# The squares of the first RMS norm, summed ahead of TensorE, in the opening of an encoder layer's input projection

**Trace summary.** The page is one execution under the profiler, slowest core; times in us unless marked ns, Lnnn a source line. Parts: engine busy times, 40 slices in busy tenths (PEclk is TensorE's granted clock), DMA queues, the critical chain, the costliest instruction groups (busy, mean ns, idle before and its releaser), DMA issues. The chain is left out here.

```text
span 888.1 us, 20634 instructions; the slowest of 8 cores (874.2 to 888.1 us)
## 1 busy us (share of the span) xinstructions
PE 805.7 (91%) x8582; PEld 728.0 (82%) x8582; DVE 518.4 (58%) x987; ACT 396.4 (45%) x768; POOL 198.6 (22%) x396
## 2 busy tenths in 40 slices
PE   5899997999968998899999897999897999999995
PEld 4799997998845556777777686899896999999994
DVE  5834467477676407776644333366777766666443
ACT  4422433253354144567444344575345544444431
POOL 4411122113260151555545440000002000000001
PEclk9999988899989999999999998999898999999998
DMA  6422514143320121222211123235462555666541
GB/s 161 136 73 82 188 49 149 49 146 110 120 88 24 39 60 34 68 67 59 52 37 35 34 75 126 73 102 184 143 191 95 177 181 183 180 183 191 184 147 48
DMA packets 58392, 95.94 MB, mean 108 GB/s; under 512 B 27542, under 2 KB 34422, under 8 KB 58172
## 3 DMA queue, kind: packets, MB, share of 16 engines
q1 hardware_dynamic: 57916, 93.56, 35.2%
q0 software_dynamic: 384, 1.07, 0.5%
HBM read 81.35 MB, written 12.47 MB: 106 GB/s over the span
## 5 line engine op out<-in xcount | busy, mean ns | idle before, releaser
L87 PE MATMUL pr_u_ps<-pr_h_hi,pr_whi 128*128 128x258 f32 x456 | 137.0, 300 | 5.2 <-DVE pr_wlo L1243 4.5
L87 PE MATMUL fi_b<-en_h_hi,en_whi 128*128 128x256 f32 x448 | 129.8, 290 | 6.5 <-DVE en_h_lo L2688 5.5
L87 PE MATMUL pr_u_ps<-pr_h_lo,pr_whi 128*128 128x258 f32 x456 | 132.1, 290 | 0.0
L87 PE MATMUL pr_u_ps<-pr_h_hi,pr_wlo 128*128 128x258 f32 x456 | 132.0, 290 | 0.0
L197 DVE TENSOR_TENSOR en_wlo<-spare,en_whi 128x1024 fp32r<-128x1024 f32 (+1 forms) x100 | 119.3, 1197 | 16.6 <-ACT en_whi L192 13.4
L87 PE MATMUL fi_b<-en_h_hi,en_wlo 128*128 128x256 f32 x448 | 128.2, 286 | 0.0
L87 PE MATMUL fi_b<-en_h_lo,en_whi 128*128 128x256 f32 x448 | 128.1, 286 | 0.0
L192 ACT ACTIVATE en_whi<-spare 128x1024 fp32r<-128x1024 f32 (+1 forms) x100 | 103.0, 1031 | 23.1 <-PE fi_b L87 23.0
L87 PEld LDWEIGHTS pr_u_ps<-pr_h_hi,pr_whi 128*128 128x128 f32 x456 | 90.2, 198 | 8.0 <-DVE pr_wlo L1243 4.2
L87 PEld LDWEIGHTS fi_b<-en_h_hi,en_whi 128*128 128x128 f32 x448 | 87.2, 195 | 7.7 <-issue 6.9
L87 PEld LDWEIGHTS pr_u_ps<-pr_h_hi,pr_wlo 128*128 128x128 f32 x456 | 89.9, 197 | 0.7 <-issue 0.5
(11 more groups left out here) (350 smaller groups left out, 1867.9 us busy)
## 6 DMA issues: line engine op xcount, KB each, us to landing
spare<-w_rest SPq DMA_DIRECT2D x92, 512.0 KB, 3.8
pr_w<-w_in SPq DMA_DIRECT2D x21, 512.0 KB, 4.6
uT<-branches SPq DMA_DIRECT2D x9, 512.0 KB, 2.9
pp_work<-xT SPq DMA_DIRECT2D x16, 258.0 KB, 3.9
blocks_a<-rf_abk SPq DMA_DIRECT2D x12, 256.0 KB, 2.1
spare<-w_rest SPq DMA_DIRECT2D x8, 384.0 KB, 3.8
blocks_a<-rw_abk SPq DMA_DIRECT2D x8, 256.0 KB, 2.5
rf_abk<-uT SPq DMA_DIRECT2D x13, 128.0 KB, 2.4
```

The source lines that it names most:

```text
L87: mm = pe.matmul(out, w[a](k), x[b](k), start=start and k == 0 and part == 0, stop=stop and k == kt - 1 and part == 2)
```

**Starting point.**

| what | value |
|---|---|
| median of 3 runs | 888.79 us (885.6 to 898.63) |
| profiled execution | 890.13 us, span of its slowest core 888.1 us |
| spans of the 8 cores | 874.2 to 888.1 us, granted clock 0.970 to 0.959 of full speed |
| PE busy in the span | 805.7 us (91%) |
| DVE / ACT / POOL busy | 518.4 / 396.4 / 198.6 us (58% / 45% / 22%) |
| core 7, 0 to 10 us | PE busy 1.17 us, DVE 0.79, ACT 2.35, POOL 1.52 |
| core 7, 10 to 20 us | PE busy 8.71 us, DVE 10.00, ACT 8.50, POOL 6.56 |
| core 7, 35 to 40 us | PE busy 3.34 us, DVE 3.03, ACT 1.88, POOL 1.04 |
| core 7, 50 to 55 us | PE busy 5.00 us, DVE 0.43, ACT 0.34, POOL 0.00 |

**Computes.**

```python
def rms_norm(x, g, eps=NORM_EPS):
    xf = x.astype(jnp.float32)
    y = xf * lax.rsqrt(jnp.mean(xf * xf, axis=-1, keepdims=True) + eps)
    return (y * g.astype(jnp.float32)).astype(x.dtype)
...
h = rms_norm(x, ln_mix_pre)
u = h @ w_in
attn = axial_gqa_attention(u[..., OFF_Q:OFF_K], u[..., OFF_K:OFF_V], u[..., OFF_V:OFF_R], q_gain, k_gain)
z = centred_shift_mix(u[..., OFF_R:OFF_GATE].astype(jnp.float32), shift_mu.astype(jnp.float32))
rw = rwkv7_bidirectional(z, w0, w_up, a0, a_up, g_up, k_k, k_a, r_k, lnx_w, lnx_b).astype(dt)
gates = jax.nn.sigmoid(u[..., OFF_GATE:IN_COLS].astype(jnp.float32)).reshape(b, n, N_BRANCH, D_MODEL)
```

**Modification.** The squares of a group are made by two engines, POOL for the quarters 0 and 1, ScalarE for 2 and 3, and POOL adds the four pieces up, slice on slice, so that TensorE sums two slices over the partitions and not eight. TensorE takes up the first block's product slice by slice, as each low part is done, and the sums of the group stand behind its product. ScalarE takes the root of group g after the high parts of group g + 1, that of the last group after the second block's weights are split. VectorE's reciprocals move from between the groups to just before the scaling of the first block's products. Squares and totals lie in five pieces of memory of their own.

```diff
@@ -1012,15 +1012,14 @@
         z_s = br_s[:, :, :].rearrange("p (i g) n -> p i g n", i=2)
         t_s = gt_s
 
-        RING = 3
-        sq_s = z_s[:, :, :, :].rearrange("p i g n -> p (i g n)")[:, 0:RING * QK * HALO].rearrange(
-            "p (r k n) -> p r k n", r=RING, k=QK)
+        piece_of = lambda tile, i: tile[:, i * QK * HALO:(i + 1) * QK * HALO].rearrange("p (k n) -> p k n", k=QK)
         u_ps = [a.ps(f"u_ps{i}") for i in range(BANKS)]
 
         const.branches, const.gates, const.projected = br_s, gt_s, uT
         ones_in, const_in, par_ready = sem("ones_in"), sem("const_in"), sem("par_ready")
         par_in, x_in = sem("par_in"), [sem(f"x_in{i}") for i in range(QUARTERS)]
-        squares, sums, stds, rstds = sem("squares"), sem("sums"), sem("stds"), sem("rstds")
+        squares, squares_act, added, sums, stds, rstds = (
+            sem(m) for m in ("squares", "squares_act", "added", "sums", "stds", "rstds"))
         h_hi_ready, h_lo_ready, mu_ready = sem("h_hi_ready"), sem("h_lo_ready"), sem("mu_ready")
         w_loaded = [sem(f"w_loaded{i}") for i in range(2)]
         w_hi_ready, w_lo_ready = sem("w_hi_ready"), sem("w_lo_ready")
@@ -1062,6 +1061,9 @@
                           const, scaled, at, uT, wd_s, ad_s, None, wait_lora, wait_stored)
 
         x_s = pre.work[:, 0:KD * HALO].rearrange("p (i k n) -> p i k n", i=QUARTERS, k=QK)
+        sq_s = [piece_of(pre.work[:, KD * HALO:], i) for i in range(4)] + [piece_of(z_s.rearrange("p i g n -> p (i g n)"), 0)]
+        sum_s, sq_s = sq_s[0:2], sq_s[2:5]
+        ADDS = 3
 
 
         START, BESIDE = products_to(B_RV[0]) + NB, 9
@@ -1125,7 +1127,10 @@
 
                         if g:
                             sp.wait_ge(h_lo_ready, KD * (g - 1) + QK * (i + 1))
-                            sp.wait_ge(squares, QUARTERS * (g - 1) + i + 1)
+                            if i < 2:
+                                sp.wait_ge(squares, 2 * (g - 1) + i + 1)
+                            else:
+                                sp.wait_ge(squares_act, 2 * (g - 1) + i - 1)
                         sp.dma_start(x_s[:, i, :, :], at["xT"][g][:, i * QK:(i + 1) * QK, :]).then_inc(x_in[i], 16)
                     if g == 0:
                         load(0)
@@ -1162,12 +1167,20 @@
                                 .then_inc(neighbours, 1)
 
                 for g in range(NB):
-                    for i in range(QUARTERS):
-                        n = g * QUARTERS + i
+                    total = sum_s[g % 2]
+                    if g >= 2:
+                        pool.wait_ge(sums, g - 1)
+                    for i in range(2):
                         pool.wait_ge(x_in[i], 16 * (g + 1))
-                        if n >= RING:
-                            pool.wait_ge(sums, n - RING + 1)
-                        pool.tensor_tensor(sq_s[:, n % RING, :, :], x_s[:, i, :, :], x_s[:, i, :, :], ALU.mult).then_inc(squares, 1)
+                        if g:
+                            pool.wait_ge(added, ADDS * g)
+                        pool.tensor_tensor(sq_s[0] if i else total, x_s[:, i, :, :], x_s[:, i, :, :], ALU.mult).then_inc(squares, 1)
+                    pool.wait_ge(squares, 2 * (g + 1))
+                    for i in range(ADDS):
+                        if i:
+                            pool.wait_ge(squares_act, 2 * g + i)
+                            pool.wait_ge(added, ADDS * g + i)
+                        pool.tensor_tensor(total, total, sq_s[i], ALU.add).then_inc(added, 1)
                 def step(what, *w):
                     if what == "opening":
                         pool.wait_ge(w_lo_ready, NB_IN)
@@ -1194,6 +1207,8 @@
 
                 def end(b, g):
 
+                    if (b, g) == (0, 0):
+                        root(NB - 1)
                     if g < NB - 1:
                         return
                     if b == NB_IN - 2:
@@ -1214,6 +1229,12 @@
                         act.wait_ge(mixed, b + 1)
                         act.activation(wd_s, wd_s, ACT.Tanh).then_inc(tanh_done, 1)
 
+                def root(g):
+
+                    act.wait_ge(sums, g + 1)
+                    act.activation(rms[:, g, :], pre.PR[:, g % 2 * 512:g % 2 * 512 + HALO], ACT.Sqrt, scale=1.0 / D,
+                                   bias=eps_s[:, :]).then_inc(stds, 1)
+
                 act.wait_ge(mu_ready, 1)
                 for g in range(NB):
                     for i in range(QUARTERS):
@@ -1221,11 +1242,14 @@
                         for k in range(i * QK, (i + 1) * QK):
                             act.activation(h_hi[:, k, g, :], x_s[:, i, k % QK, :], ACT.Copy, scale=ln_s[:, k:k + 1])\
                                 .then_inc(h_hi_ready, 1)
+                        if i >= 2:
+                            if g:
+                                act.wait_ge(added, ADDS * (g - 1) + i)
+                            act.activation(sq_s[i - 1], x_s[:, i, :, :], ACT.Square).then_inc(squares_act, 1)
                         if g == 0 and i == QUARTERS - 1:
                             split(0)
-                    act.wait_ge(sums, QUARTERS * (g + 1))
-                    act.activation(rms[:, g, :], pre.PR[:, g % 2 * 512:g % 2 * 512 + HALO], ACT.Sqrt, scale=1.0 / D,
-                                   bias=eps_s[:, :]).then_inc(stds, 1)
+                    if g:
+                        root(g - 1)
                 def step(what, u):
                     if what == "square":
                         act.wait_ge(mixed, (B_K if u == 0 else max(B_Q)) + 1)
@@ -1255,6 +1279,8 @@
                         dve.wait_ge(mixed, b - 1)
                         dve.wait_ge(middles, b - 1)
                     if b == 0:
+                        dve.wait_ge(stds, g + 1)
+                        dve.reciprocal(rms[:, g, :], rms[:, g, :]).then_inc(rstds, 1)
                         dve.wait_ge(rstds, g + 1)
                     dve.tensor_tensor(u_s[b % 2][:, g, :], u_ps[n % BANKS][:, 0:HALO], rms[:, g, :], ALU.mult)\
                         .then_inc(u_scaled, 1)
@@ -1285,8 +1311,6 @@
                             .then_inc(h_lo_ready, 1)
                     if g == 0:
                         split(0)
-                    dve.wait_ge(stds, g + 1)
-                    dve.reciprocal(rms[:, g, :], rms[:, g, :]).then_inc(rstds, 1)
                 dve.wait_ge(const_in, const.LOADED)
                 dve.tensor_scalar(const.rkh[:, :], const.par[:, R_K, :], 0.5, None, ALU.mult)
                 dve.tensor_scalar(const.halves[:, :, :], const.par[:, :, :], 0.5, None, ALU.mult).then_inc(const.halved, 1)
@@ -1305,28 +1329,32 @@
             @block.tensor
             def _(pe):
                 def sum_squares(g):
-                    for n in range(g * QUARTERS, (g + 1) * QUARTERS):
-                        pe.wait_ge(squares, n + 1)
-                        if g >= 2:
-                            pe.wait_ge(stds, g - 1)
-                        for k in range(QK):
-                            mm = pe.matmul(pre.PR[:, g % 2 * 512:g % 2 * 512 + HALO], const.ones[:, :], sq_s[:, n % RING, k, :],
-                                           start=n % QUARTERS == 0 and k == 0, stop=n % QUARTERS == QUARTERS - 1 and k == QK - 1)
-                        mm.then_inc(sums, 1)
+                    pe.wait_ge(added, ADDS * (g + 1))
+                    if g >= 2:
+                        pe.wait_ge(stds, g - 1)
+                    for k in range(QK):
+                        mm = pe.matmul(pre.PR[:, g % 2 * 512:g % 2 * 512 + HALO], const.ones[:, :], sum_s[g % 2][:, k, :],
+                                       start=k == 0, stop=k == QK - 1)
+                    mm.then_inc(sums, 1)
 
                 def begin(b, g):
                     n = at_product[b, g]
-                    if b == 0:
-
-                        sum_squares(g)
-                        pe.wait_ge(h_lo_ready, KD * (g + 1))
                     if g == first(b):
                         pe.wait_ge(w_lo_ready, b + 1)
                     if n >= BANKS:
                         pe.wait_ge(u_scaled, n - BANKS + 1)
-                    product(pe, u_ps[n % BANKS][:, 0:HALO],
-                            (lambda k: w_hi[b % 2][:, k, :], lambda k: w_lo[b % 2][:, k, :]),
-                            (lambda k: h_hi[:, k, g, :], lambda k: h_lo[:, k, g, :]), KD).then_inc(product_done, 1)
+                    w = (lambda k: w_hi[b % 2][:, k, :], lambda k: w_lo[b % 2][:, k, :])
+                    h = (lambda k: h_hi[:, k, g, :], lambda k: h_lo[:, k, g, :])
+                    if b:
+                        product(pe, u_ps[n % BANKS][:, 0:HALO], w, h, KD).then_inc(product_done, 1)
+                        return
+
+                    for k in range(KD):
+                        pe.wait_ge(h_lo_ready, KD * g + k + 1)
+                        mm = product(pe, u_ps[n % BANKS][:, 0:HALO], [lambda _, w=w, k=k: w(k) for w in w],
```

(3 more changed lines are left out.)

**After the run.** About level: a run takes 0.4% more time than it did.

Over 20 executions of each kernel the one after takes 894.12 us as a median, the one before 889.9; the ratio is 1.004, 95% interval 1.0025 to 1.0054. It is slower by 0.4%, where 882 us, 0.8% less than before, were forecast. In the profiled execution the cores span 877.8 to 891.8 us.

What follows compares the result with a forecast made beforehand. The second block's start was to count, with VectorE pacing the opening: 16.3 us, three groups of 5.7 to 6.2, 1.2 for its low part and 0.3 to 0.6 waits give near 36 us, 6.8 earlier; 888.8 becomes 882, range 876 to 889.

Steps and rivals of the forecast that it cites:

- What bounds the opening: Opening before the second block of weights: VectorE's 5.22 us low parts and 1.77 us reciprocal, PE nearly as full, 6.9 us a group.
- The price of a low part: Opening's groups: 0.42 us with POOL idle, 0.65 beside it, so 5.7 us a group, 6.2 where x's reload is the loop.
- POOL's operations at 1.08 us each: Opening's groups after the change: POOL does five operations a group, each of 1.08 us.
- The first weights ready at 16.3 us: Start of the opening: the first low parts of weights end near 16.3 us, as before.
- TensorE no longer the limit: Opening: twelve of sixteen passes leave PE, 2.7 us a group and 10.9 in all, so PE stops being the limit.
- Late reciprocals fit beside the second block: Beside PE's 11.5 us block: four reciprocals and four scalings take about 9 us, and five banks give room.
- What is gained or lost in the opening passes to the end unchanged: Behind the opening: PE-bound work should keep the second block's 6.8 us gain, so 888.8 becomes 882.
- The strongest way to the other side: Opening: POOL stretches a group to 7.5 us, sums hold PE, reciprocals hold banks; second block at 44 us, kernel 890.

**Why the prediction was wrong.**

The main cause: in the opening VectorE's low parts and POOL's operations both read SBUF at the same time and get in each other's way, and the change gives POOL twelve additions for the eight squares that it takes away. The 32 low parts kept VectorE busy for 21.0 us on the mean of the cores before and for 29.1 after. Those 8.1 us use up the 7 us of reciprocals (four of 1.76 us) that had moved out of the way, and the low part of the second block's weights started 1.2 us later (41.5 for 40.3 us), where the forecast had the block 6.8 us earlier. With POOL's additions left out of the kernel after, the low parts took 16.8 us, the second block came at 36.7 us and the kernel took 0.9959 of before. That is where the forecast gain went. That the kernel is even 0.4% slower goes back in good part to TensorE's clock: fed at VectorE's slower pace TensorE stood idle in between, and with its waits filled by passes whose result nothing reads the kernel took 0.9997 of before for 1.004.

- **What bounds the opening, said to be VectorE's and TensorE's 6.9 us a group: right.** Between the groups the reciprocals were on the path. With these alone made late the second block came 1.6 us earlier, and no more, as TensorE's passes were nearly as long.
- **The price of a low part, 0.65 us beside POOL and so 5.7 to 6.2 us a group: the step that failed.** 0.65 was a mean over time in which POOL was busy only in part. A low part takes 0.48 us or waits out a POOL operation, 1.27 us beside a square and 1.50 beside an addition for most, and the kernel after had 17.5 long ones of 32 for 11.5 before. From the end of the first weights' low part to the end of the fourth group's low parts, three groups took 23.6 us on the mean (16.9 to 40.5 us), 7.9 each. An estimate from those durations: if each of POOL's 8 squares and 12 additions stretched one low part, 8 of 1.27, 12 of 1.50 and 12 of 0.48 us would be 33.9 us; the durations added up to 31.3 (29.1 us busy, as neighbours overlap), since some operations met none. Before, POOL's 16 squares met low parts less often; the rest fell on reciprocals, on other work and on idle time. With only the second input of each low part read from PSUM and POOL working as much, every low part took 0.48 us and the 32 took 13.6 us; the second block came at 35.7 us. The Trainium skill, "SBUF — State Buffer", section "Who interferes with whom", says that a VectorE instruction with two SBUF inputs contends with a GpSimd instruction that reads SBUF, that this is an exclusive lock, and that issue order decides which of the two is blocked. The trace agrees: every low part over 0.7 us long in the kernel after, 140 on eight cores, began beside a POOL operation already under way and ended 0.28 to 0.29 us behind its end.
- **POOL's operations at 1.08 us each: too low for the additions.** That row was of squares, which read one tile twice. Additions took 1.29 us even where nothing held them up, so POOL's work in the opening went from 18.1 to 25.3 us on the mean of the cores, not to 21.6 (20 of 1.08).
- **The first weights ready at 16.3 us, as before: off by 1 us on the mean.** Their low part ended at 16.9 us and not 15.8 as before: the low parts of the first group, which already met additions, took 6.7 us for 5.4.
- **TensorE no longer the limit: right on five of eight cores.** There the second block's first product followed the low part of its weights within 0.1 us. On the other three, which were those with the clock halved for 6.8 us, the last group's sums held it up by 1.2 to 1.5 us, so that on the mean it came at 43.2 us for 41.6 before, 1.6 us later and not 1.2. With the twelve sum passes a group given back to TensorE and no additions on POOL, it was full from 25 us on, the weights were there at 38.6 us and it came to the second block at 41.8 us on the core looked at.
- **Late reciprocals fit beside the second block: right.** Made late in the kernel before, they cost nothing up to the fifth block, and that kernel measured 0.9972 (0.9937 to 1.0006).
- **What is gained or lost in the opening passes to the end unchanged: wrong.** The second block is 1.2 us late, the fifth 1.9, and the mean span of all cores 4.3 us longer (885.5 for 881.2). TensorE, fed slice by slice at VectorE's pace, was busy 10.4 of the 15 us from 25 to 40, where it had been busy 13.6, and on seven of eight cores its clock then fell to the lower level (1.2 GHz for 2.4) for 3.4 to 6.8 us, between 35 and 45 us: the granted clock was 0.82 on the mean from 35 to 40 us and 0.76 from 40 to 45, and 1.00 before the change. With passes that nothing reads put into those waits, the clock stayed at 1.00 there, and the kernel took 0.9997 of before although its second block came 0.9 us later still, behind a first group that had ended 1.2 us later by chance. By the median time, set by the slowest core, the whole measured loss of 0.4% hangs on the clock. The mean core says about half of it: it was 4.3 us longer than before in the kernel after and 2.0 us longer with the waits filled (882.9 for the 880.8 of the executions beside it), and these 2.0 us are as much as its second block was late (42.4 for 40.3 us). Not all of that is the dip itself: 4.2 us at half the clock on the mean of the cores are worth 2.1 us at most, an estimate, and by the fifth block only 0.7 us of loss had been added to that of the second.
- **The strongest way to the other side** named POOL's stretching of VectorE to 7.5 us a group, a second block at 44 us and 890 us. The stretching is the mechanism that came, with 7.9 us a group and TensorE at the second block at 43.2 us on the mean; that the last group's sums hold up TensorE showed on three cores, by 1.2 to 1.5 us, and late reciprocals alone cost nothing up to the fifth block. It had no term for the clock, and the forecast gave it too little weight: the range ended at 889, below it.

**What to carry to other kernels.**

Work moved to POOL is not free for VectorE even where POOL is idle half of the time: in this kernel, with both reading SBUF and VectorE's instruction reading two tensors there, a POOL operation could hold one VectorE instruction for its own length. A mean duration from a stretch with POOL partly busy then says little of a stretch with it full; ask for minimum, median and maximum of one instruction and look for two humps. A wait of VectorE of this kind shows as a longer instruction and not as idle time. Where TensorE is to be fed in small pieces as they come, look at the granted clock of the stretches after, not only at when the next phase starts: here more was lost behind the change than in it.

**What the runs showed of the hardware.**

- The contention falls mostly on one side. On core 6 POOL's squares took 1.05 us with VectorE's second operand in PSUM and 1.17 with it in SBUF, its additions 1.29 and 1.31; VectorE's low parts more than doubled, from 13.6 to 29.1 us on the mean of the cores. Many short instructions met few long ones, and a long one stopped one short one: 18 of 32 on that core, beside 20 operations of POOL.
- A reciprocal has one input, and each took 1.75 to 1.77 us in the kernel before and in the kernel after with the reciprocals back, where POOL worked beside most of them, as in the kernel after, where it was done.
- In the kernel after, TensorE's clock fell to the lower level between 35 and 45 us on seven of eight cores, with TensorE busy 10.4 of the 15 us from 25 to 40 and no wait above 1.1 us on any core. The Trainium skill, "TensorE: Matmul & The Clock Gate", section "Part 1: The HAM clock gate", says that activity releases the throttle and that idleness brings it back; the run with the waits filled agrees. The busy time of those 15 us alone does not put the runs in order: without the additions TensorE was busy 11.4 us of them and no core had the dip at 35 to 45 us; with the second input from PSUM it was busy 12.1 us and three cores had it.
- The clock over the whole kernel goes with the opening. Where TensorE was busy 13.6 to 15.0 of those 15 us (before, late reciprocals, all sums on TensorE, waits filled) it was 0.965 to 0.966 on the mean of all timed executions, where it was busy 10.4 to 12.1 (after, no additions, PSUM input, reciprocals back) 0.962 to 0.963. In these last the gain also shrank: without the additions the fifth block was 3.6 us early, and the mean span of all cores 2.2 us shorter (879.0 for 881.2). For the kernel after, the run with the waits filled shows that TensorE's idle time in the opening is what lowers it; by what way that acts on a clock hundreds of us later was not tried and stays open. Nor was it tried why, with the waits filled, the slowest core came out at 886.9 us on the mean, as for the kernel before (887.0), though the mean core was 2.0 us longer (882.9 for the 880.8 of the executions beside it).
